# One in six of the weight-rest subtractions of the expert layer runs on GpSimd instead of VectorE

### Which function is being tuned?

```python
def _swiglu(x, w1, w3, w2):
    return (jax.nn.silu(x @ w1) * (x @ w3)) @ w2

def moe_swiglu(x, w_router, b_router, w1, w3, w2):
    logits = (x @ w_router).astype(jnp.float32) + b_router.astype(jnp.float32)
    top_vals, top_idx = lax.top_k(logits, TOP_K)
    top_w = jax.nn.softmax(top_vals, axis=-1)
    gates = jnp.sum(jax.nn.one_hot(top_idx, N_EXPERTS, dtype=jnp.float32) * top_w[..., None], axis=-2)
    out = jnp.zeros_like(x)
    for e in range(N_EXPERTS):           # 8 experts, 1024 x 3584 and 3584 x 1024
        out = out + gates[..., e:e + 1].astype(x.dtype) * _swiglu(x, w1[e], w3[e], w2[e])
    return out
```

### Which lines change?

Of the units, those with u mod 6 = 3 (7 of an expert's 42, 56 of 336) get their rest from GpSimd, with the same subtraction on the same tiles. They have a semaphore of their own, which TensorE waits for instead of VectorE's. VectorE leaves these units out. In the last expert GpSimd does its row fetches between its subtractions of units 9 and 15, and 21 and 27, where it waited for a count of finished units before.

```diff
--- before.py
+++ after.py
@@ -136,6 +136,11 @@
     return 2 * MOE_ORDER.index((kind, g)) + c
 
 
+def by_pool(u):
+
+    return u % SHORTS == 3
+
+
 def turned_in(g):
 
     return moe_unit_of("w1", 1, 1) if g == 0 else moe_unit_of("w2", g - 1, int(g < GROUPS_E - 1))
@@ -144,6 +149,10 @@
 ROWS_FETCHED = (9, 21)
 PUT_PICKED, PUT_TURNED, PUT_COPIED = 5, 8, 11
 ROWS_SUMMED, ROWS_TURNED, ROWS_ADDED = (14, 26), (18, 30), (20, 32)
+
+
+REST_POOL = [u for u in range(UNITS) if by_pool(u)]
+REST_DVE = [u for u in range(UNITS) if not by_pool(u)]
 
 
 CONST_W = {"ident": 128, "ones": 128, "head_mean": 128, "before": 128, "from_here": 128,
@@ -410,7 +419,7 @@
         last_y, last_scattered, turn_added = [sem(f"last_y{i}") for i in range(2)], sem("last_scattered"), sem("turn_added")
         y_weighed, place_moved = sem("y_weighed"), sem("place_moved")
         moe_x_short, moe_x_ready = sem("moe_x_short"), sem("moe_x_ready")
-        moe_w_short, moe_dve_rest = sem("moe_w_short"), sem("moe_dve_rest")
+        moe_w_short, moe_dve_rest, moe_pool_rest = sem("moe_w_short"), sem("moe_dve_rest"), sem("moe_pool_rest")
         moe_unit_done, moe_silu_done, moe_h_full = sem("moe_unit_done"), sem("moe_silu_done"), sem("moe_h_full")
         moe_h_turned, moe_h_short, moe_h_done = sem("moe_h_turned"), sem("moe_h_short"), sem("moe_h_done")
         moe_y_copied, z_summed = sem("moe_y_copied"), sem("z_summed")
@@ -577,7 +586,9 @@
 
         def rest_ready(u, it):
 
-            return moe_dve_rest, it * UNITS + u + 1
+            if by_pool(u):
+                return moe_pool_rest, it * len(REST_POOL) + REST_POOL.index(u) + 1
+            return moe_dve_rest, it * len(REST_DVE) + REST_DVE.index(u) + 1
 
         def unit_half(u):
 
@@ -730,18 +741,38 @@
                     pool.wait_ge(dve_tile_done, LAYER_D + 3 * DT)
                     nc.gpsimd.memset(clear_rows, 0.0).then_inc(rows_clear, 1)
 
+            def expert_rest(it, u):
+
+                slot, half = unit_half(u)
+                pool.wait_ge(moe_w_short, it * UNITS + u + 1)
+                nc.gpsimd.tensor_tensor(ring_lo[slot][:, half], ring[:, slot, half], shorts[u % SHORTS][:, :], ALU.subtract)\
+                    .then_inc(moe_pool_rest, 1)
+
             def experts(turn):
                 base = EXPERTS * turn
-                for i in range(QT):
-                    pool.wait_ge(moe_unit_done, (base + EXPERTS - 1) * UNITS + ROWS_FETCHED[i] - SHORTS)
-                    pool.wait_ge(y_stored, 16 * ((EXPERTS - 1) * (turn + 1) + 1))
-                    pool.wait_ge(x_rows_turned, base + EXPERTS)
-                    if i or turn:
-                        pool.wait_ge(y_turned, QT * turn + i)
-                    for k in range(2):
-                        pool.indirect_dma_start(picked_rows[k], None, rows_out,
-                                                bass.IndirectOffsetOnAxis(row_index[:, 2 * k + i:2 * k + i + 1], 0))\
-                            .then_inc(y_picked, 16)
+
+                def rest(it):
+                    for u in range(SHORTS, UNITS + SHORTS):
+                        if by_pool(u % UNITS):
+                            expert_rest(it + u // UNITS, u % UNITS)
+                for u in range(SHORTS):
+                    if by_pool(u):
+                        expert_rest(base, u)
+                with pool.Fori(0, EXPERTS - 1) as e:
+                    rest(e + base)
+                for u in range(SHORTS, UNITS):
+                    if by_pool(u):
+                        expert_rest(base + EXPERTS - 1, u)
+                    if u in ROWS_FETCHED:
+                        i = ROWS_FETCHED.index(u)
+                        pool.wait_ge(y_stored, 16 * ((EXPERTS - 1) * (turn + 1) + 1))
+                        pool.wait_ge(x_rows_turned, base + EXPERTS)
+                        if i or turn:
+                            pool.wait_ge(y_turned, QT * turn + i)
+                        for k in range(2):
+                            pool.indirect_dma_start(picked_rows[k], None, rows_out,
+                                                    bass.IndirectOffsetOnAxis(row_index[:, 2 * k + i:2 * k + i + 1], 0))\
+                                .then_inc(y_picked, 16)
 
             pool.wait_ge(rows_cleared, ROWS_CLEAR)
             pool.wait_ge(act_tile_done, x_tok_at)
@@ -2088,15 +2119,17 @@
                             for half in range(2):
                                 tokens_rest(it + 1, half)
                         ahead = u + SHORTS
-                        if ahead < UNITS:
-                            expert_rest(it, ahead)
-                        elif not last:
-                            expert_rest(it + 1, ahead - UNITS)
+                        if not by_pool(ahead % UNITS):
+                            if ahead < UNITS:
+                                expert_rest(it, ahead)
+                            elif not last:
+                                expert_rest(it + 1, ahead - UNITS)
 
                 for half in range(2):
                     tokens_rest(base, half)
                 for u in range(0 if turn else 2, SHORTS):
-                    expert_rest(base, u)
+                    if not by_pool(u):
+                        expert_rest(base, u)
                 with dve.Fori(0, EXPERTS - 1) as e:
                     one(e + base, False)
                 one(base + EXPERTS - 1, True)
```

### Where does the old version spend its time?

The page is one execution under the profiler, slowest core; times in us unless marked ns, Lnnn a source line. Parts: engine busy times, 40 slices in busy tenths (PEclk is TensorE's granted clock), DMA queues, the critical chain, the costliest instruction groups (busy, mean ns, idle before and its releaser), DMA issues.

```text
span 2144.2 us, 28974 instructions
## 1 busy us (share of the span) xinstructions
PE 2082.5 (97%) x11722; PEld 1799.3 (84%) x11722; DVE 1448.1 (68%) x1471; ACT 964.9 (45%) x1029; POOL 75.5 (4%) x43
## 2 busy tenths in 40 slices
PE   8999999999999999999999999999999979989998
PEld 7977899998877888888888888888888868768998
DVE  4332677764332678888888888898889942356765
ACT  0133210002133157777878787777877732331000
POOL 1001200000001110000000000000000000100000
PEclk9999999999999989999999999999999999999999
DMA  9632479652633359999999999999999963324520
GB/s 350 221 133 88 159 260 326 249 160 72 237 102 108 144 215 377 375 385 385 378 385 377 381 382 382 372 380 380 381 384 395 382 226 123 118 79 157 197 99 20
DMA packets 175853, 553.30 MB, mean 258 GB/s; under 512 B 9248, under 2 KB 97952, under 8 KB 132368
## 3 DMA queue, kind: packets, MB, share of 16 engines
q1 hardware_dynamic: 166928, 517.55, 65.3%
q10 hardware_dynamic: 6912, 25.02, 2.9%
q0 software_dynamic: 1920, 9.40, 1.2%
HBM read 528.09 MB, written 23.59 MB: 257 GB/s over the span
## 4 chain that ended last, share of the span: by engine, by line
PE 95%; DVE 3%; ACT 1%; issue 1%; DMA 0%; DVEq 0%; SPq 0%; ACTq 0%
PE act_ps L1005 29%; PE dve_ps L1030 14%; PE act_ps L828 12%; PE dve_ps L933 9%; PE act_ps L933 9%; PE dve_ps L828 8%; PE job_ps L966 6%; PE job_ps L880 1%; PE job_ps L1013 1%; PE job_ps L899 1%; PE act_ps L1141 1%; PE job_ps L911 1%; PE dve_ps L1346 1%; PE job_ps L1346 1%; PE job_ps L887 0%
## 5 line engine op out<-in xcount | busy, mean ns | idle before, releaser
L2028 DVE TENSOR_TENSOR weights_rest<-weight_ring,expert_short 128x2048 fp32r<-128x2048 f32 x336 | 763.0, 2289 | 105.4 <-ACT expert_short L1514 105.0
L1514 ACT ACTIVATE expert_short<-weight_ring 128x2048 fp32r<-128x2048 f32 x336 | 640.5, 1917 | 102.5 <-PE act_ps L1005 69.6
L1005 PE MATMUL act_ps<-expert_short,tokens_short 128*128 128x512 f32 x896 | 355.4, 397 | 3.9 <-DVE tokens_rest L2038 3.9
L1005 PE MATMUL act_ps<-weights_rest,tokens_short 128*128 128x512 f32 x896 | 350.3, 391 | 0.0
L1005 PE MATMUL act_ps<-expert_short,tokens_rest 128*128 128x512 f32 x896 | 350.2, 391 | 0.0
L1419 ACT ACTIVATE arena_mla<-act_ps 128x256 f32<-128x256 f32 (+1 forms) x80 | 32.4, 405 | 409.1 <-PE act_ps L933 345.4
L1005 PEld LDWEIGHTS act_ps<-expert_short,tokens_short 128*128 128x128 f32 x896 | 168.9, 189 | 37.9 <-DVE weights_rest L2028 4.2
L1005 PEld LDWEIGHTS act_ps<-expert_short,tokens_rest 128*128 128x128 f32 x896 | 168.9, 188 | 36.3
L1005 PEld LDWEIGHTS act_ps<-weights_rest,tokens_short 128*128 128x128 f32 x896 | 169.1, 189 | 33.7
L1957 DVE TENSOR_TENSOR weights_rest<-weight_ring,ffn_weights_short 128x2048 fp32r<-128x2048 f32 x66 | 151.3, 2292 | 2.3
L933 PE MATMUL act_ps<-ffn_in_short,ffn_weights_short 128*128 128x256 f32 x480 | 138.9, 289 | 5.4 <-DVE ffn_in_rest L2369 3.2
(11 more groups left out here) (324 smaller groups left out, 3534.6 us busy)
## 6 DMA issues: line engine op xcount, KB each, us to landing
weight_ring<-in_moe_w SPq DMA_DIRECT2D x336, 1024.0 KB, 7.0
weight_ring<-in_w_in SPq DMA_DIRECT2D x44, 1024.0 KB, 7.2
weight_ring<-in_ffn_w SPq DMA_DIRECT2D x32, 1024.0 KB, 7.1
weight_ring<-in_w_out SPq DMA_DIRECT2D x12, 1024.0 KB, 6.2
weight_ring<-in_w_gate SPq DMA_DIRECT2D x11, 1024.0 KB, 5.3
weight_ring<-in_w_up SPq DMA_DIRECT2D x11, 1024.0 KB, 7.8
weight_ring<-in_w_down SPq DMA_DIRECT2D x10, 1024.0 KB, 6.9
weight_ring<-in_w_ple_gate SPq DMA_DIRECT2D x8, 1024.0 KB, 6.5
```

The costliest lines, as they stand in the source:

```text
L1005: m = nc.tensor.matmul(bank[0:CAP, :], a[:, 4 * c + k, :], w[:, k, :], start=(c == k == i == 0), stop=(c == 1 and k == 3 and i == 2))
L1514: nc.scalar.activation(shorts[u % SHORTS][:, :], ring[:, slot, half], ACT.Copy).then_inc(moe_w_short, 1)
L2028: V.tensor_tensor(ring_lo[slot][:, half], ring[:, slot, half], shorts[u % SHORTS][:, :], ALU.subtract)\
```

### How fast was the old version?

| | before |
|---|---|
| time, median of 3 (lowest to highest) | 2142.46 us (2141.77 to 2145.97) |
| the profiled execution's own time | 2145.97 us |
| its span in the profile | 2144.2 us |
| TensorE matmul busy | 2082.5 us (97%) |
| VectorE busy | 1448.1 us (68%) |
| ScalarE busy | 964.9 us (45%) |
| GpSimd busy | 75.5 us (4%) |
| mean granted TensorE clock, 1 being full speed | 0.989 |

### Did it help?

Change in run time: +0.81%.

The change made the kernel slower: 2163.48 us against 2143.78 us, both medians of four executions on one chip (2157.91 to 2166.07, and 2141.77 to 2145.97). The ratio is 1.0081, with a 95% interval of 1.0057 to 1.0103. The forecast was no change, and its range ended at 2148.

What follows compares the result with a forecast made beforehand. The prediction took TensorE to bound the kernel where the change acts. Nothing gained from VectorE's 128 us and nothing lost to the moved units' longer latency summed to 0 us, so 2142.5 us, between 2139.0 and 2148.0.

Steps and rivals of the forecast that it cites:

- TensorE sets the pace and VectorE's time isn't on the path: In the layer, TensorE is busy for all 200 us from 900 to 1100 us; taking 128 us off VectorE gives nothing.
- a moved unit has some 7 us to spare, so no wait arises: Moved units: copy and GpSimd subtraction take 6.4 us of 14.1 us before TensorE wants the rest; no wait at layer start either.
- the sum is 0 us: Whole kernel: nothing gained from VectorE's 128 us, nothing lost to a moved unit's longer latency, so 0 us change.
- The prediction's strongest argument against itself: Moved units: shared memory access stops VectorE while GpSimd subtracts, 17.1 us needed per 16.9, about 2153 us; slower in general 0.14.

### Why was the prediction wrong?

**The main cause.** While GpSimd reads its two operands, VectorE's subtraction, which has both inputs in SBUF, the engines' on-chip working memory, is stopped, and the other way round; whichever starts first is finished first. All 56 of GpSimd's subtractions met one of VectorE's, and stretched them by 148 us in sum, more than the 128 us (56 times 2.289) that were taken off VectorE; GpSimd's own, 4.62 us where it was first, took up to 6.26 us. VectorE works through its queue in order, and the product of the hidden values stands behind the stopped subtraction. In nine places that product came too late for TensorE: 10.3 us of waits, a stretch of 7 us at half clock (0.51 granted) behind the longest of them, and in all 15.1 us more in the layer, of an execution that took 19.6 us more. With GpSimd filling the same units with zeros, which writes but hardly reads, no subtraction of VectorE took over 2.295 us, and the layer took its old time.

**That TensorE sets the pace and VectorE's time isn't on the path: right.** With the fill, VectorE's idle time before its subtractions rose from 105.4 to 229.9 us, and the layer took 925.3 us from its first transposes to its last, as before. There was nothing to gain.

**That a moved unit has some 7 us to spare, so no wait arises: right for the unit, and the wrong thing to look at.** TensorE never waited for a rest of GpSimd's. It waited for another instruction of VectorE's, the product of the hidden values, for which no slack was worked out. In an expert's last group the product is due one unit, 2.72 us, after the matmuls that it needs; in the other groups two units, 5.44 us. Before the change it was ready 2.16 us after them in that last group, so 0.56 us were to spare, and 3.36 us after them with the change. In the groups with 5.44 us the delay was nearly always absorbed.

**The step that failed** is "the sum is 0 us": it put GpSimd's work beside VectorE's as if the two were independent, and so had no term for what 56 GpSimd subtractions do to VectorE's own. They stretched VectorE's by 148 us and made TensorE wait for 10.3. The trace of the kernel before had the answer, in one place early on. These are VectorE's and GpSimd's rows there:

```profile
44.30 8.75 DVE L1931 TENSOR_TENSOR weights_rest<-weight_ring,layer_weights_short 128x2048 fp32r<-128x2048 f32 x1
...
43.21 7.70 POOL L705 TENSOR_TENSOR arena_bias<-arena_bias,consts_sb 128x3072 f32<-128x3072 f32 x1 [8.70 <-DMA arena_bias<-in_na_rpb]
```

The same kind of subtraction took 8.75 us where the eleven others of its line took 2.29, and ended at 53.05, 2.14 us after GpSimd's operation (50.91). The prediction read the mean of GpSimd's subtraction, but not what stood beside it.

What did overlap undisturbed there was of another kind. One of GpSimd's subtractions of the kernel before ran from 730.57 to 735.08 us, and beside it VectorE did four operations with one input in PSUM (`dve_ps`, which TensorE's matmuls write):

```profile
732.02 2.48 DVE L1808 SCALAR_TENSOR_TENSOR pre_norm<-dve_ps,pre_norm 128x512 f32<-128x512 f32 x4 [3.10 <-PE dve_ps L828]
```

They took 0.62 us each, start to start, and were not stopped. The Trainium skill, "SBUF — State Buffer", section "Who interferes with whom", has this as a rule: a VectorE instruction with two SBUF inputs contends with a GpSimd instruction that reads SBUF, not with one that only writes it, and the one that starts second is blocked in full until the first is done. The traces agree with each part: 148 us of stretch beside the subtraction, none beside the fill, none for operations with an input in PSUM, and 6.77 us for GpSimd where VectorE was first.

**The prediction's strongest argument against itself was the right mechanism with the wrong price.** It let VectorE stand for GpSimd's whole 4.52 us and asked if VectorE could still keep up, which gave 2153 us. VectorE did keep up: it was stopped for 2.6 us each time (148/56), since GpSimd usually began some 2.2 us before VectorE's next copy was ready, and it still had 110.2 us of idle time in the layer. What it lost was not throughput but punctuality. With four units of each expert on GpSimd, none of them just ahead of a product due early, VectorE was stopped 32 times and the kernel took 0.9998 of its old time. With the one unit ahead of an expert's last product on GpSimd, it took 5.4 us more.

**What stays open.** About 5 of the 19.6 us between the profiled executions lie behind the layer: 2.9 in the layer norm's sparse matmuls, with a granted clock of 0.74 over 20 us and of 0.91 before, and 2 later. In the profiled execution of the kernel with the fill the same part had 0.76 against 0.90 over 35 us; whether the whole 0.2% that it lost comes from there isn't shown. Why the half clock lasts longer there in some executions wasn't settled. The size of the loss also varies: 13 executions of the changed kernel took 2151.80 to 2166.07 us. The wait of the first group can come and go with which engine starts first: in the one trace with the last moved unit of each expert back on VectorE it was GpSimd that stood there, 6.77 us in place of 4.62, and the wait was missing. That the spread comes from there is likely, but not shown.

### What carries over to other kernels?

Before work goes to an idle engine, look in the trace for a place where the two engines already run the same kinds of operation side by side, and compare those durations with the median. Moving subtractions with two SBUF operands from VectorE to GpSimd relieved nothing here: 56 taken off, and VectorE's busy time with them rose from 763.0 to 775.2 us. And where an engine works in order, what a delay costs is decided by the instruction behind it that is due soonest, not by the engine's share of busy time.

### What did the runs show of the hardware?

The time that an engine stands for the other is reported as busy time of the instruction that stands, not as a wait: the 56 long subtractions appear in the profile as 4.12 to 6.72 us of work, and the list of waits has no line for it. GpSimd's fill of 4094 16-bit numbers per partition took 3.51 us and left VectorE's subtractions at 2.29 us.
